# The two parts of x in x's own column order, in a two-layer attention, recurrence and mixture-of-experts trunk

### What is the reference?

```python
def moe(x, w_router, bias, w_gate_up, w_down, ws_gate_up, ws_down):
    B, S, D = x.shape
    xf = x.reshape(B * S, D)
    idx, w = route(xf, w_router, bias)
    y = routed_experts(xf, idx, w, w_gate_up, w_down) + swiglu(xf, ws_gate_up, ws_down)
    return y.reshape(B, S, D)

for layer in range(DEPTH):
    ...
    x = layer_norm(ALPHA * x + h, ln_gain[layer, 0], ln_bias[layer, 0])
    h = moe(x, ...)
    x = layer_norm(ALPHA * x + h, ln_gain[layer, 1], ln_bias[layer, 1])
```

### Which lines change?

`x_hi` and `x_lo` keep the column order of `x`. The split on both engines and the residual's moving operand run over neighbouring elements; the gathers read their 128 weight columns at a step of eight elements. Values, instruction counts and the order of the instructions are otherwise as before.

```diff
-        x_hi = sb("x_hi", [P, TT, J, P], F32R)
-        x_lo = sb("x_lo", [P, TT, J, P], F32R)
+        x_hi = sb("x_hi", [P, TT, D], F32R)
+        x_lo = sb("x_lo", [P, TT, D], F32R)
...
                         t = pe.matmul(ps[:, bank, i * 2 * P:(i + 1) * 2 * P].rearrange("p (u c) -> p u c", u=2),
-                                      half[:, tt, j, :], pick[:, :, tt, :], start=(n == 0), stop=(n == 3))
+                                      half[:, tt, j:D:J], pick[:, :, tt, :], start=(n == 0), stop=(n == 3))
...
                             for a in (alpha_hi, alpha_lo):
                                 for part_ in (x_hi, x_lo):
-                                    pe.matmul(ps[:, tt * HALVES + half, :].rearrange("t (p j) -> t p j", j=J), a[:],
-                                              part_[:, tt, :, 64 * half:64 * (half + 1)].rearrange("t j p -> t p j"),
+                                    pe.matmul(ps[:, tt * HALVES + half, :], a[:], part_[:, tt, half * BANK:(half + 1) * BANK],
                                               start=False, stop=False, skip_group_check=True)
...
-                f(x_hi[:, tt, :, :], x[:, tt, :].rearrange("t (p j) -> t j p", j=J)).then_inc(xhi_ok, 1)
+                f(x_hi[:, tt, :], x[:, tt, :]).then_inc(xhi_ok, 1)
...
-                tt_op(x_lo[:, tt, :, :], x[:, tt, :].rearrange("t (p j) -> t j p", j=J),
-                      x_hi[:, tt, :, :].bitcast(F32), ALU.subtract).then_inc(x_split, 1)
+                tt_op(x_lo[:, tt, :], x[:, tt, :], x_hi[:, tt, :].bitcast(F32), ALU.subtract).then_inc(x_split, 1)
```

More of the change, by code:

```diff
@@ L1022, in overflow @@
                                     for k, (tt, half) in enumerate([(tt, half) for tt in range(TT) for half in (x_hi, x_lo)]):
-                                        t = pe.matmul(ps[:, 4, c * P:(c + 1) * P], half[:, tt, j, :], pick[:, 0, tt, :],
+                                        t = pe.matmul(ps[:, 4, c * P:(c + 1) * P], half[:, tt, j:D:J], pick[:, 0, tt, :],
                                                       start=(k == 0), stop=(k == 3))
```

### Where does the old version spend its time?

The page is one execution under the profiler, slowest core; times in us unless marked ns, Lnnn a source line. Parts: engine busy times, 40 slices in busy tenths (PEclk is TensorE's granted clock), DMA queues, the critical chain, the costliest instruction groups (busy, mean ns, idle before and its releaser), DMA issues.

```text
span 1311.3 us, 19418 instructions
## 1 busy us (share of the span) xinstructions
PE 1233.5 (94%) x7525; PEld 630.8 (48%) x7526; DVE 289.2 (22%) x667; ACT 317.9 (24%) x753; POOL 0.2 (0%) x4
## 2 busy tenths in 40 slices
PE   9998999999998988899999999999999998889896
PEld 5444554444444444444478555554444444444442
DVE  1233541101111111110305933511111111111013
ACT  1233322212122111222114531222122121222121
POOL 0000000000000000000000000000000000000000
PEclk9999999999999999999999999999999999999998
DMA  8363679999999999999853337699999999999995
GB/s 290 128 276 108 246 258 376 424 423 426 425 422 425 428 424 424 425 425 420 326 211 130 129 116 280 247 367 425 425 426 423 424 427 426 425 424 425 426 420 205
DMA packets 64768, 455.09 MB, mean 347 GB/s; under 512 B 5824, under 2 KB 6224, under 8 KB 30672
## 3 DMA queue, kind: packets, MB, share of 16 engines
q1 hardware_dynamic: 64720, 454.41, 84.7%
HBM read 453.34 MB, written 1.05 MB: 347 GB/s over the span
## 4 chain that ended last, share of the span: by engine, by line
PE 66%; DMA 27%; DVE 2%; ACT 2%; issue 1%; SPq 1%; DVEq 0%
PE ps L779 20%; DMA odd<-in_moe_w_gate_up 19%; PE ps L573 9%; PE ps L818 8%; PE ps L751 5%; PE ps L600 4%; DMA w_dn<-in_moe_w_down 4%; PE ps L584 4%; PE ps L829 4%; DMA w_gu<-in_moe_w_gate_up 2%; PE ps L840 2%; PE ps L929 1%; DMA stream<-in_hgrn_w_in 1%; PE ps L794 1%; PE ps L918 1%
## 5 line engine op out<-in xcount | busy, mean ns | idle before, releaser
L1190 ACT ACTIVATE work<-ps 128x256 f32<-128x256 f32 (+3 forms) x252 | 119.8, 477 | 620.4 <-PE ps L779 434.8
L779 PE MATMUL ps<-odd,work 128*64 128x512 f32 x832 | 195.7, 624 | 31.8 <-DMA odd<-in_moe_w_gate_up 31.5
L779 PE MATMUL ps<-stream,work 128*32 128x512 f32 x768 | 171.1, 598 | 11.2 <-DMA w_gu<-in_moe_w_gate_up 8.8
L779 PE MATMUL ps<-w_gu,work 128*32 128x512 f32 x768 | 171.2, 599 | 0.0
L573 PE MATMUL ps<-stream,xT 128*128 128x512 f32 x320 | 142.8, 597 | 0.4 <-DMA stream<-in_attn_w_in 0.2
L1852 DVE TENSOR_TENSOR y_lo<-ps,y_hi 128x512 fp32r<-128x512 f32 x104 | 71.9, 692 | 302.1 <-ACT y_hi L1190 302.1
L779 PEld LDWEIGHTS ps<-odd,work 128*64 128x64 f32 x832 | 66.4, 143 | 148.1 <-issue 148.1
L1847 DVE SCALAR_TENSOR_TENSOR work<-work,small,ps 128x256 f32<-128x256 f32 x52 | 25.0, 481 | 478.6 <-ACT work L1190 463.6
L751 PE MATMUL ps<-pick,x_hi 128*128 128x256 f32 x416 | 114.2, 307 | 0.0
L751 PEld LDWEIGHTS ps<-pick,x_hi 128*128 128x128 f32 x416 | 78.9, 190 | 58.9 <-issue 58.9
L751 PE MATMUL ps<-pick,x_lo 128*128 128x256 f32 x416 | 103.5, 282 | 0.0
(11 more groups left out here) (220 smaller groups left out, 1053.5 us busy)
## 6 DMA issues: line engine op xcount, KB each, us to landing
w_gu<-in_moe_w_gate_up SPq DMA_DIRECT2D x44, 2048.0 KB, 22.7
odd<-in_moe_w_gate_up SPq DMA_DIRECT2D x44, 2048.0 KB, 24.5
w_dn<-in_moe_w_down SPq DMA_DIRECT2D x52, 1024.0 KB, 25.5
odd<-in_moe_w_down SPq DMA_DIRECT2D x48, 1024.0 KB, 22.3
stream<-in_moe_w_gate_up SPq DMA_DIRECT2D x22, 2048.0 KB, 16.6
stream<-in_moe_w_down SPq DMA_DIRECT2D x24, 1024.0 KB, 23.9
odd<-in_moe_w_gate_up SPq DMA_DIRECT2D x16, 1024.0 KB, 16.9
stream<-in_hgrn_w_in SPq DMA_DIRECT2D x8, 2048.0 KB, 8.6
```

Source lines behind the costliest of these rows:

```text
L779: t = pe.matmul(ps[a:b, bank, :], xg[:, u, j, a:b], gate_up_of(s)[:, j * BANK:(j + 1) * BANK], start=(j == 0), stop=(j == J - 1))
L1190: return nc.scalar.activation(out_, in_, func, **kw)
```

### What were the times without the change?

| what | before |
|---|---|
| time, median of three | 1314.1 us |
| time of the profiled execution, and its span | 1313.1 us, 1311.3 us |
| TensorE busy, its share of the span | 1233.5 us, 94% |
| ScalarE busy, VectorE busy | 317.9 us, 289.2 us |
| DMA, mean over the span | 347 GB/s |
| granted TensorE clock, mean | 0.985 |
| gather matmuls, L751 (832) | 282 to 283 ns each by the median |
| residual matmuls, L929 (32) | 667 ns each by the median |
| x_lo subtractions, L1591 (4) | 2031 ns each by the median |
| TensorE's waits for gate_up loads, at L779 | 31.5 us on odd, 8.8 us on w_gu |

### What did the forecast say?

The prediction took full DMA engines (share 1.01, 425 GB/s) to bound the stretch from the residual through the expert loop. 1314.1 us less 0.6 for the splits and perhaps 0.3 for the residual, gathers 0, gave 1313.3 us, range 1309.5 to 1317.

### Faster or slower?

Slower: a run takes 3.0% more time than it did.

| | before | after |
|---|---|---|
| time, median | 1315.43 us (4 runs, 1313.13 to 1317.5) | 1353.19 us (4 runs, 1352.39 to 1354.22) |
| profiled execution, and its span | 1313.1 us, 1311.3 us | 1353.42 us, 1351.6 us |
| TensorE busy, share of the span | 1233.5 us, 94% | 1313.4 us, 97% |
| waits of TensorE for gate_up loads | 40.3 us | none in its list of waits |
| granted clock, mean | 0.985 | 0.995 |

The kernel before ran a fourth time here (1317.5 us), which moves its median from 1314.1 to 1315.43 us. The change makes the kernel slower by 3%: the ratio over repeated runs is 1.0296, interval 1.0279 to 1.0312; the quotient of the two medians above, 1.0287, lies inside it.

A forecast was written before the change was run, and what follows sets the result against it.

The forecast's parts named there:

- The load should stay hidden: 0 us.: Gathers: weight loads at a step of eight stay hidden, as the transposes of x suggest, 0.11 us apart; cost 0 us.
- this way to slower: Gathers: FP32R weights beside 256 moving columns make each of 832 matmuls 0.12 us longer, about 1365 us; slower given 0.09.
- the residual's saving: Residual matmuls, moving operand read over neighbours: about 4.2 us less TensorE work per layer, 8.5 us in both.
- this saving is worth next to nothing while the transfers set the pace: Residual to end of expert loop: DMA engines full, time won becomes a longer wait for weights; perhaps 0.3 us reaches the end.
- the splits: The x_hi and x_lo passes, read at neighbours: 1.0 to 1.3 us estimated; gain 0.3 us per layer, 0.6 us in all.
- ScalarE's copy behind x_hi: ScalarE's xT copy, held back by x_hi: starts only some 0.3 us earlier, because the transposes end at about 160.4 us.

### Why was the prediction wrong?

The main cause of the measured outcome is the step of eight in the gathers' weight loads. In the kernel after, eight gather matmuls take 1.81 to 2.14 us (2.07 on average over the 104 rows on its chain of waits) in place of 0.95 to 1.15 us (1.08 over 56 rows); with nothing but that step undone the kernel took 1313.34 us, against 1353.19 us with it.

**The step that failed: "The load should stay hidden: 0 us."** It is the term for the gathers' weight loads, put at nothing. The prediction took the price of a weight load at a step of eight from the transposes of x, which already had that step and stood 0.11 us apart. The step of eight cost 0.12 us for each of 832 gathers instead. The error was to carry a row from a transpose to a matmul. In one run that put both side by side, transposes of the same columns stood 0.11 us apart at a step of one and of eight, while matmuls with these weights stood 0.24 us apart at a step of eight, and that with FP32R weights and with FP32 weights alike. Why the transpose is spared is open: no run here looked into it, nor into whether it holds x as its weights at all or as its moving operand.

The slow steps are those at which neighbouring elements no longer share 16 bytes. With the data laid out so that the gathers' step was two elements (8 bytes), they stood 0.12 us apart and the kernel took 1312.89 us; with a step of four (16 bytes) eight of them took 1.75 to 2.07 us and the kernel 1346.24 us. A step of three was not run. The Trainium skill, "SBUF — State Buffer", section "Specifications (TRN2)", says that SBUF has lines of 16 bytes and that at least two hits on a line are needed for full bandwidth. The weight loads agree: 0.12 us at a step of two, 0.23 us at a step of four.

**The prediction named this way to slower, but mis-sized it and gave it 0.09.** It priced the route at 0.12 us x 832 = 100 us, less 49 us that the DMA waits and the cheaper residual absorb, and came to 1365 us; 1353.19 us was measured. The 0.12 us was right. By the rows of eight gathers on the two chains (2.07 us on average in place of 1.08) 104 x 0.99 us is 103 us more TensorE time. Of that, the residuals give back 8.3 us. TensorE's waits for expert weights from memory vanish, 41.2 us (31.5 and 8.8 us for gate_up, 0.9 us for down), while idle time ahead of the gate_up groups with no releaser in the profile grows by 2.3 us (4.8 in place of 2.5): 38.9 us less idle time. The term that was left out is the clock. In the kernel before, TensorE stood idle ahead of several groups and ran them more slowly. Two timeline rows and a row of the chain of the kernel before, then three of its windows (the granted clock is the third number from the end of a row):

```profile
480.23 8.78 PE L779 MATMUL ps<-odd,work 128*64 128x512 f32 x32 [3.15 <-DMA odd<-in_moe_w_gate_up]
...
1140.54 7.09 PE L779 MATMUL ps<-odd,work 128*64 128x512 f32 x32 [3.05 <-DMA odd<-in_moe_w_gate_up]
```

```profile
1234.23 8.77 PE ps L779 x64
```

```profile
228.74:235.76 7.02, 7.02 (x33) 2.21 (x33) 0.97 (x4) 0.00 (x0) 0.00 (x0) 1.00 1.01 432
480.23:489.03 8.80, 8.80 (x33) 3.20 (x33) 0.00 (x0) 0.00 (x0) 0.00 (x0) 0.81 1.03 435
...
1235.00:1238.00 3.00, 3.00 (x16) 0.82 (x12) 0.00 (x0) 0.00 (x0) 0.00 (x0) 0.50 0.99 412
```

After 3.15 us of idle time the granted clock is 0.81 and the group takes 8.80 us in place of 7.02 us; a share of 0.81 means that part of the stretch ran at the lower of the two levels, 1.2 GHz in place of 2.4, as from 1235 to 1238 us, where the share is 0.50. Not every wait cost clock: the group behind 3.05 us of idle time at 1140.54 us took 7.09 us. Six groups of 32 on the chain of the kernel before cost 11.1 us over the 7.10 us of an undisturbed one, and a seventh stretch, the 64 matmuls at 1234.23 us behind a wait of 1.85 us, took 8.77 us in place of 7.00 us: 12.9 us in all. In the kernel after TensorE never waits for weights there, the clock stays at 1.00 in the expert loop, and these 12.9 us come back. The sum is 103 - 8.3 - 38.9 - 12.9 = 42.9 us against 40.3 us between the two spans; the last 2.6 us are not assigned.

**Right: the residual's saving.** Expected were 4.2 us per layer; its chain row went from 7.96 to 3.79 us, 4.17 us.

**Right: that this saving is worth next to nothing while the transfers set the pace.** With the cheap residual and splits but the gathers' weights from neighbours, the kernel took 1313.34 us (ratio 0.9991, 0.9979 to 1.0004), which is the time that the prediction gave for the change; that it agrees to 0.1 us is luck, as the runs of that kernel spread from 1311.02 to 1314.68 us. And only while they do: with the slow gathers and the old residual it took 1360.72 us, 7.5 us above the kernel after. A term that is free to gain in one regime is paid nearly in full in the other, and the slow gathers moved the kernel from one to the other.

**Right, and small: the splits.** 1.0 to 1.3 us was estimated for 1,024 columns; 1.06 us for x_hi and 1.22 us for x_lo were measured, from 2.17 and 2.03 us. ScalarE's copy behind x_hi started 0.28 us earlier, as expected (0.3 us), but TensorE's next matmuls only 0.07 us; the effect on the end is too small to be seen in the runs.

### What carries over to other kernels?

Price a load by a row of the same kind of instruction: a transpose that reads at a step didn't show what a matmul's weights cost at that step. Where one layout has to serve a weight load and a moving read, the reads that occur 832 times decide, not the 32. With 4-byte weights a step of two, which leaves two elements in each 16 bytes, was free here, and a step of four was not.

A stage that the transfers set has slack for TensorE that can be counted: its waits and what the clock loses behind them, here 38.9 + 12.9 us. A saving inside it was worth next to nothing, a loss cost about what exceeds it, and beyond it a saving counted again.

### What did the runs show of the hardware?

- The two operands of a matmul differ in what they bear. With FP32R weights at a step of two elements the matmuls stand as close as with neighbours (0.12 us apart, 256 moving columns); a moving operand of 512 columns at a step of two takes 0.45 us in place of 0.23 us, little less than at a step of 128 (0.49 us). In the kernel with blocks of two the residual took 7.22 us, with blocks of four (16 bytes in a run) 4.10 us, with plain neighbours 3.79 us. So in these runs the moving read came near its full pace only with all four elements of 16 bytes, the weight load with two. The Trainium skill, "Advanced Engine Details and Errata", section "SBUF Cachelines", asks for at least two hits on a line; the weight loads agree with that, the moving reads at 0.45 us don't, and the measurement decides.
- With weights at a step of eight the distance is 0.24 us with 128 moving columns and with 256, and 0.25 us with 512: it hardly depends on the moving operand. With neighbours as weights and 128 or 256 moving columns it is 0.11 and 0.12 us.
- The load of a transpose is longer at a step of eight too (193 ns in place of 141 ns), yet the transposes stay 0.11 us apart. That x is their stationary operand is inferred from the trace's names, not tested.
